# Token-tile order in the gate and final norm of a two-layer decoder, and moved transposes in its dense feed-forward

**Profiler page.** One profiled execution on the slowest core, in us unless ns is written; L12 is line 12 of the kernel. 1 busy time (PEld: TensorE's weight loads), 2 busy tenths in 40 slices (PEclk: granted clock), 3 DMA queues, 4 the chain that ended last, 5 costly groups with the idle time before them and its releaser, 6 DMA issues.

```text
span 1585.4 us, 18326 instructions
## 1 busy us (share of the span) xinstructions
PE 1490.4 (94%) x6972; PEld 1088.7 (69%) x6972; DVE 923.2 (58%) x1146; ACT 791.1 (50%) x962; POOL 39.2 (2%) x51
## 2 busy tenths in 40 slices
PE   6978999999999998979999899998999999999966
PEld 5867778887788887868863588734788446886325
DVE  5665544454669876579950299710998206994015
ACT  4574434443657654467830377601777105783014
POOL 0000000000000251000000000000000000000000
PEclk7998999999999998889999999999999999999998
DMA  7322645554454521099989999999999999999981
GB/s 292 133 93 94 212 159 186 186 181 144 141 189 159 199 80 53 14 370 420 420 341 420 420 420 420 419 414 421 420 419 421 411 420 420 420 420 412 420 347 40
DMA packets 66655, 458.59 MB, mean 289 GB/s; under 512 B 9216, under 2 KB 9728, under 8 KB 11904
## 3 DMA queue, kind: packets, MB, share of 16 engines
q1 hardware_dynamic: 64592, 451.33, 71.3%
q0 software_dynamic: 1008, 4.19, 0.7%
q10 hardware_dynamic: 960, 1.82, 0.3%
HBM read 456.26 MB, written 1.05 MB: 288 GB/s over the span
## 4 chain that ended last, share of the span: by engine, by line
PE 79%; DMA 10%; DVE 5%; ACT 4%; issue 2%; SPq 0%; DVEq 0%; ACTq 0%
PE ps L1969 20%; PE ps L1971 20%; PE ps L1970 20%; PE ps L2508 8%; DMA raw<-in_experts_dram 8%; PE ps L2532 3%; DMA in_aT_lo<-in_experts_dram 2%; PE ps L2194 1%; PE ps L1951 1%; DVE wlo L1249 1%; PE ps L2438 1%; ACT whi L684 1%; DMA raw<-in_panels_dram 1%; PE ps L2363 0%; DVE cv L1587 0%
## 5 line engine op out<-in xcount | busy, mean ns | idle before, releaser
L1249 DVE TENSOR_TENSOR wlo<-raw,whi 128x1024 fp32r<-128x1024 f32 (+2 forms) x192 | 225.8, 1195 | 180.1 <-ACT whi L684 179.2
L684 ACT ACTIVATE whi<-raw 128x1024 fp32r<-128x1024 f32 (+2 forms) x192 | 194.4, 1026 | 210.4 <-PE ps L1971 195.9
L1822 DVE TENSOR_TENSOR wlo<-raw,whi 128x1024 fp32r<-128x1024 f32 x192 | 228.7, 1221 | 55.5 <-ACT whi L1082 50.1
L1082 ACT ACTIVATE whi<-raw 128x1024 fp32r<-128x1024 f32 x192 | 200.3, 1058 | 59.4 <-PE ps L1971 36.5
L1969 PE MATMUL ps<-whi,xe_hi 128*128 128x512 f32 x448 | 177.5, 396 | 9.7 <-DVE wlo L1822 7.4
L1971 PE MATMUL ps<-whi,xe_lo 128*128 128x512 f32 x448 | 176.3, 394 | 0.0
L1970 PE MATMUL ps<-wlo,xe_hi 128*128 128x512 f32 x448 | 176.0, 393 | 0.0
L1969 PE MATMUL ps<-whi,xT_hi 128*128 128x512 f32 (+2 forms) x352 | 142.5, 405 | 11.2 <-DVE xT_lo L1457 4.9
L1970 PE MATMUL ps<-wlo,xT_hi 128*128 128x512 f32 (+2 forms) x352 | 139.8, 397 | 0.0
L1971 PE MATMUL ps<-whi,xT_lo 128*128 128x512 f32 (+2 forms) x352 | 139.7, 397 | 0.0
L1876 DVE TENSOR_TENSOR act_e<-sg_e,ps 128x512 f32<-128x512 f32 (+1 forms) x16 | 9.9, 621 | 222.4 <-PE ps L2508 222.4
(11 more groups left out here) (416 smaller groups left out, 2668.2 us busy)
## 6 DMA issues: line engine op xcount, KB each, us to landing
raw<-in_experts_dram SPq DMA_DIRECT2D x168, 1024.0 KB, 16.9
raw<-in_panels_dram SPq DMA_DIRECT2D x90, 1024.0 KB, 4.9
in_end<-in_experts_dram SPq DMA_DIRECT2D x28, 1024.0 KB, 17.6
in_xT_lo<-in_experts_dram SPq DMA_DIRECT2D x28, 1024.0 KB, 18.0
in_act<-in_experts_dram SPq DMA_DIRECT2D x28, 1024.0 KB, 17.8
hn<-in_experts_dram SPq DMA_DIRECT2D x28, 1024.0 KB, 17.0
in_pT<-in_experts_dram SPq DMA_DIRECT2D x28, 1024.0 KB, 17.0
in_aT_lo<-in_experts_dram SPq DMA_DIRECT2D x28, 1024.0 KB, 17.3
```

Of the source, the lines that this page charges most:

```text
L684: a.activation(whi[:, q % SPL, 0:n, 0:width], raw[:, ring(starts, i) % RAW, k:k + n, 0:width], ACT.Copy).then_inc(hi_done, 1)
L1082: a.activation(whi[:, q % SPL, :, :], panel[:, k:k + HK, :], ACT.Copy).then_inc(s.hi_done, 1)
L1249: v.tensor_tensor(wlo[:, q % SPL, 0:n, 0:width], raw[:, ring(starts, i) % RAW, k:k + n, 0:width], whi[:, q % SPL, 0:n, 0:width], ALU.subtr ...
L1822: v.tensor_tensor(wlo[:, q % SPL, :, :], panel[:, k:k + HK, :], whi[:, q % SPL, :, :], ALU.subtract).then_inc(s.lo_done, 1)
```

**Starting point.**

| | before |
|---|---|
| median of 3 runs | 1583.79 us (1581.98 to 1584.73) |
| the profiled execution: its own time | 1587.34 us |
| the profiled execution: span | 1585.4 us |
| TensorE matmul busy | 1490.4 us (94%) |
| VectorE busy | 923.2 us (58%) |
| ScalarE busy | 791.1 us (50%) |
| mean granted TensorE clock | 0.966 of full |
| chain that ended last | PE 79%, DMA 10%, DVE 5%, ACT 4%, issue 2% |

**Task.**

```python
def even_layer(h, p_i, mix_norm, w_in, ..., ffn_norm, ffn_wg, ffn_wu, ffn_wd, ple_proj, ple_gate_norm, ple_gate):
    ...
    h = h + jnp.concatenate([o_a, o_b], axis=-1) @ w_out          # attention and recurrence
    h = h + swiglu(rmsnorm(h, ffn_norm), ffn_wg, ffn_wu, ffn_wd)  # dense feed-forward, D_FF = 3584
    return ple_add(h, p_i, ple_proj, ple_gate_norm, ple_gate)

def odd_layer(h, p_i, ..., moe_norm, router, exp_wg, exp_wu, exp_wd, ple_proj, ple_gate_norm, ple_gate):
    h = h + ssd_mixer(rmsnorm(h, mix_norm), ...)
    h = h + moe_swiglu(rmsnorm(h, moe_norm), router, exp_wg, exp_wu, exp_wd)  # top 2 of 8 experts
    return ple_add(h, p_i, ple_proj, ple_gate_norm, ple_gate)

def swiglu(h, wg, wu, wd):
    return (jax.nn.silu(h @ wg) * (h @ wu)) @ wd

def ple_add(h, p_i, proj, gate_norm, gate_w):
    emb = (p_i @ proj).astype(F32)
    g = jax.nn.sigmoid((rmsnorm(h, gate_norm) @ gate_w).astype(F32))
    return h + (g * emb).astype(h.dtype)

def rmsnorm(x, g):
    xf = x.astype(F32)
    y = xf * lax.rsqrt(jnp.mean(xf * xf, axis=-1, keepdims=True) + NORM_EPS)
    return (y * g.astype(F32)).astype(x.dtype)

def reference(x, p, ...):          # x (1, 256, 1024), p (2, 1, 256, 256), all float32
    h = x
    ...                            # even_layer, then odd_layer
    return rmsnorm(h, final_norm)
```

**Change tried.** Dense feed-forward: the transposes of piece 0 go to banks 4 and 5, so the gate products of piece 2 no longer wait for banks 0 and 1; the transposes of the last piece are issued before, not behind, the down products of the last but one. Tail: ScalarE and VectorE read the flag and branch before they take the last expert's result, TensorE behind its scatter as before; the scatter signals each token tile by itself; adding, scaling, transposing and splitting go tile by tile; the gate products run in the order (half 0, tile 0), (0, 1), (1, 0), (1, 1); the sigmoid, the embedding add and the squares of the final norm go by half and tile, the squares of half 0 ahead of those of half 1. The line for the rarely needed pass is kept.

```diff
@@ -873,7 +873,7 @@
 
             def aT_part_hi(s, nt, count, j):
                 a.wait_ge(s.aT_ps, count + (j + 1))
-                bank = 0 if nt == 2 else 4 + j % 2
+                bank = (0 if j else 4) if nt == 2 else 4 + j % 2
                 dst = (aT_hi if nt == 2 else ae_hi)[:, j % 2, :, :].rearrange("p k (t c) -> p t k c", t=nt)
                 a.activation(dst, ps[:, bank:bank + nt, :].rearrange("p t (k c) -> p t k c", k=4),
                              ACT.Copy).then_inc(s.aT_hi, 1)
@@ -889,8 +889,9 @@
                 if j:
                     splits(ends[base + FFN_AT["u", j, 1]] + LAG)
                     aT_part_hi(dense, NT, 0, j - 1)
+            splits(ends[base + FFN_AT["d", FCH - 3, 1]] + LAG)
+            aT_part_hi(dense, NT, 0, FCH - 1)
             splits(ends[base + FFN_AT["d", FCH - 2, 1]] + LAG)
-            aT_part_hi(dense, NT, 0, FCH - 1)
             splits(ends[base + NEXP - 2] + LAG)
             turn_hi(2, 0)
             splits(ends[base + NEXP - 1] + LAG)
@@ -1200,7 +1201,6 @@
                         large(main, starts["experts"], NTH[m], m, NTH[m] == 0)
                     else:
                         paired(m)
-                finished(NE - 1)
 
             def rest_act():
                 large(rest, 0, 0, 0, True)
@@ -1212,20 +1212,65 @@
             a.wait_ge(flag_set, 1)
             some = a.value_load(flag[0:1, 0:1], min_val=0, max_val=1)
             with a.If(some != 0):
+                finished(NE - 1)
                 rest_act()
+                a.wait_ge(rest.summed, NE)
+            gate0, gate1 = chunks["o_gate0"], chunks["o_gate1"]
             sent[0] = ends[starts["experts"] + NE * NEXP - 1]
-            splits(ends[chunks["o_gate0"].first])
-            norm(5, scratch)
-            turn_hi(5, 0)
-            turn_hi(5, 1)
+            a.activation(warm[:, 0:1], eps, ACT.Sqrt)
+            splits(ends[gate0.first])
+            finished(NE - 1)
+            splits(ends[gate0.last])
+            group = GROUP["o_ple"]
+            for t in range(NT):
+                a.wait_ge(gate_ple, 3 + t)
+                step(a.activation(scratch, h[:, t, :], ACT.Square, accum_out=stat[:, 0, t:t + 1]))
+                for half in range(2):
+                    a.wait_ge(tp_ps, group + 2 * t + half + 1)
+                    a.activation(xT_hi[:, 4 * half:4 * half + 4, tok(t)],
+                                 ps[:, 4 + 2 * t + half, :].rearrange("p (k c) -> p k c", k=4), ACT.Copy).then_inc(tp_hi, 1)
+            a.activation(stat[:, 1, :], stat[:, 0, :], ACT.Sqrt, scale=1.0 / DM, bias=eps).then_inc(rms, 1)
             preload(ACT.Sigmoid)
-            embed_gate("o", 5, 0)
-            embed_gate("o", 5, 1)
-            a.activation(warm[:, 0:1], eps, ACT.Sqrt)
+
+            def gated_by(half, t):
+
+                c = (gate0, gate1)[half]
+                if t == 0:
+                    a.wait_ge(o_ps, 5 + half)
+                else:
+                    a.wait_ge(half_used, ends[c.last])
+                a.wait_ge(rstd_ready, 6)
+                a.activation(sg[:, half, t, :], ps[:, c.banks + t, 0:WC], ACT.Sigmoid, scale=stat[:, 2, t:t + 1]).then_inc(
+                    chunk_act, 1)
+
+            def final_square(half, t):
+
+                a.wait_ge(gate_ple, 5 + 2 * half + t)
+                ins = a.activation(act[:, half, t, :], h[:, t, half * WC:(half + 1) * WC], ACT.Square,
+                                   accum_out=stat[:, 3 * half, t:t + 1])
+                if half == 0:
+                    ins.then_inc(grms, 1)
+                else:
+                    step(ins)
+
+            def final_root(t):
+
+                a.wait_ge(rstd_ready, 7)
+                a.activation(stat[:, 1, t:t + 1], stat[:, 3, t:t + 1], ACT.Sqrt, scale=1.0 / DM,
+                             bias=stat[:, 0, t:t + 1]).then_inc(rms, 1)
+
+            gated_by(0, 0)
+            splits(ends[gate1.last])
+            gated_by(0, 1)
             for t in range(NT):
-                a.wait_ge(gate_ple, 5 + t)
-                step(a.activation(scratch, h[:, t, :], ACT.Square, accum_out=stat[:, 0, t:t + 1]))
-                a.activation(stat[:, 1, t:t + 1], stat[:, 0, t:t + 1], ACT.Sqrt, scale=1.0 / DM, bias=eps).then_inc(rms, 1)
+                final_square(0, t)
+            for t in range(NT):
+                gated_by(1, t)
+                a.activation(warm[:, t:t + 1], eps, ACT.Sqrt)
+                final_square(1, t)
+                final_root(t)
+                if t == 0:
+                    a.activation(warm[:, 2:3], eps, ACT.Sigmoid)
 
 
         @block.vector
@@ -1504,8 +1549,9 @@
                 prod(dense, NT, ends[u1], j, j)
                 if j:
                     aT_part_lo(dense, NT, j - 1, j - 1)
+            splits(ends[base + FFN_AT["d", FCH - 3, 1]] + LAG)
+            aT_part_lo(dense, NT, FCH - 1, FCH - 1)
             splits(ends[base + FFN_AT["d", FCH - 2, 1]] + LAG)
-            aT_part_lo(dense, NT, FCH - 1, FCH - 1)
             for half in range(2):
                 last = base + NEXP - 2 + half
                 cols = slice(half * WC, (half + 1) * WC)
@@ -1898,9 +1944,6 @@
                         large(main, starts["experts"], NTH[m], m, NTH[m] == 0)
                     else:
                         paired(m)
-                finished(NE - 1)
-                add_result(main, NE, gate_of, RANK[NE - 1])
-                v.wait_ge(main.summed, NE)
 
             def rest_dve():
                 select(rest, slot[:, 1:2], 0)
@@ -1914,26 +1957,69 @@
             main_dve()
             v.wait_ge(flag_set, 1)
             some = v.value_load(flag[0:1, 0:1], min_val=0, max_val=1)
+            last = RANK[NE - 1]
             with v.If(some != 0):
+                finished(NE - 1)
+                v.wait_ge(main.back_ps, NE + 1)
+                add_result(main, NE, gate_of, last)
+                v.wait_ge(main.summed, NE)
                 rest_dve()
-            v.sem_inc(gate_ple, 1)
+                v.memset(gate_of[:, :, last:last + 1], 0.0).then_inc(flag_set, 1)
+                v.wait_ge(flag_set, 2)
+                v.wait_ge(main.y_hi, NE + 1)
+            gate0, gate1 = chunks["o_gate0"], chunks["o_gate1"]
             sent[0] = ends[starts["experts"] + NE * NEXP - 1]
-            v.wait_ge(gate_ple, 3)
-            scaled(5, 0)
-            scaled(5, 1)
-            splits(ends[chunks["o_gate0"].first])
+            splits(ends[gate0.first])
+            finished(NE - 1)
+            splits(ends[gate0.first] + 1)
+            v.wait_ge(gain_in, 16 * 5)
+            group = GROUP["o_ple"]
+
+            def added(t):
+
+                v.wait_ge(main.back_ps, NE + t)
+                v.scalar_tensor_tensor(h[:, t, :], ps[:, 4 + 2 * t:6 + 2 * t, :].rearrange("p b c -> p (b c)"),
+                                       gate_of[:, t, last:last + 1], h[:, t, :], ALU.mult, ALU.add).then_inc(gate_ple, 1)
+
+            def scaled_tile(t):
+
+                v.wait_ge(gate_ple, 3 + t)
+                for half in range(2):
+                    cols = slice(half * WC, (half + 1) * WC)
+                    v.tensor_tensor(hn[:, t, cols], h[:, t, cols], gain[:, cols], ALU.mult).then_inc(hg_ready, 1)
+
+            def low_tile(t):
+
+                for half in range(2):
+                    v.wait_ge(tp_hi, group + 2 * t + half + 1)
+                    at = (slice(None), slice(4 * half, 4 * half + 4), tok(t))
+                    v.tensor_tensor(xT_lo[at], ps[:, 4 + 2 * t + half, :].rearrange("p (k c) -> p k c", k=4), xT_hi[at],
+                                    ALU.subtract).then_inc(tp_lo, 1)
+
+            added(0)
+            scaled_tile(0)
+            added(1)
+            low_tile(0)
+            scaled_tile(1)
+            splits(ends[gate0.last])
+            low_tile(1)
             factor(5)
-            turn_lo(5, 0)
-            turn_lo(5, 1)
-            ple("o", 0)
-            c = chunks["o_gate1"]
-            splits(ends[c.last] + LAG)
-            v.wait_ge(*evacuated(c.number))
-            for t in range(NT):
-                step(v.tensor_tensor(emb[:, t, WC:], emb[:, t, WC:], sg[:, 1, t, :], ALU.mult))
-                v.tensor_tensor(h[:, t, WC:], h[:, t, WC:], emb[:, t, WC:], ALU.add).then_inc(gate_ple, 1)
+
+            def embedded(half, t):
+
+                cols = slice(half * WC, (half + 1) * WC)
+                v.wait_ge(chunk_act, evacuated(chunks["o_emb1"].number)[1] + 2 * half + t + 1)
+                step(v.tensor_tensor(emb[:, t, cols], emb[:, t, cols], sg[:, half, t, :], ALU.mult))
+                v.tensor_tensor(h[:, t, cols], h[:, t, cols], emb[:, t, cols], ALU.add).then_inc(gate_ple, 1)
+
+            embedded(0, 0)
+            splits(ends[gate1.last])
+            embedded(0, 1)
+            v.wait_ge(grms, 4)
+            v.tensor_scalar(stat[:, 0, :], stat[:, 0, :], 1.0 / DM, EPS, ALU.mult, ALU.add).then_inc(rstd_ready, 1)
             v.wait_ge(gain_in, 16 * 6)
```

(56 more changed lines are left out.)

**Predicted.** The prediction took TensorE to bound the dense feed-forward; 8.2 us there plus 5.7 us in the tail made 13.9 us, taken as 13, for a forecast of 1571.0 us, range 1566 to 1578.

**Outcome.** The kernel now needs 1.0% less time.

The changed kernel took 1568.14 us (median of 4 runs, 1566.8 to 1569.35) against 1583.65 us before, also the median of 4. The medians are 15.5 us apart; the ratio of the runs is 0.9898 (16.2 us less), its 95% interval 0.9881 to 0.9915, or 13.5 to 18.8 us less. Predicted were 1571.0 us, 1566 to 1578. The profiled execution took 1566.8 us, its span 1564.5 us.

What follows compares the result with a forecast made beforehand.

Steps and rivals of the forecast that it cites:

- The direction: Whole kernel: faster by over 0.2% with chance 0.94, within 0.2% 0.03, slower 0.03.
- the dense part: Dense feed-forward, TensorE between 150 and 410 us: two gaps and the lower clock behind them go, 8.2 us.
- the tail: From the last expert's result to the end: earlier start, transposes between products and shorter close together give 5.7 us.
- Two waits of 2.4 us go, and 1.7 us of lower clock behind each: Dense feed-forward, before piece 2's gate products and at the last piece: 2 x (2.4 + 1.7) = 8.2 us.
- What is won ahead of the experts moves everything behind: Experts' stage: their transfers start behind routing, so time won ahead of it moves everything; no size of its own.
- The first gate product starts 4.4 us sooner: Tail: transposes start near 1544, products need only eight transposes instead of sixteen and start near 1546.7, 4.4 us sooner.
- the two weight splits ahead of the result: Tail: two weight splits of some 1.2 us each now stand ahead of the last expert's result and its add.
- VectorE's branch, most of 4.8 us, leaves the path: Tail, between add and transposes: VectorE's flag and branch, most of 4.8 us, fall into its wait for the last expert.
- One microsecond goes to transposes between the products: Tail, gate products: transposes that move between the products take back 1 us of the 4.4 us.
- The close gets 2.3 us shorter: Behind the last product, 10.3 us before: one tile's sigmoid, half-row squares and one output instead of two save about 2.3 us.
- The sum, 13.9 us less a microsecond for new small waits: Whole kernel: 8.2 + 5.7 = 13.9 us, taken as 13 because finer handshakes likely bring a new small wait.
- The way to slower: Dense waits only move, splits and TensorE's branch delay transposes, three 1.28 us table loads lengthen the close: 1588 us; slower 0.03.

**Why the prediction was right, and where its tail was too small.**

The direction, the range and the dense part held; the tail was mis-sized. The main cause of the 15.5 us between the medians is twofold: two gaps of TensorE in the dense feed-forward went with the clock loss behind them, 8.3 us by the profile, and the tail from the last expert's product to the end shrank from 50.6 to 41.9 us, 8.7 us. Of these 8.7 us, 4.0 go with ScalarE's and VectorE's branch (moved alone in the kernel before, it made the tail that much shorter), the rest with the order by token tile. In whole executions the dense part alone gave 6.2 us (4.1 to 8.2) and the tail part alone 6.3 us (3.6 to 9.2).

- **Two waits of 2.4 us go, and 1.7 us of lower clock behind each: 8.2 us.** Right. The stage from the first piece's transposes to the router took 464.0 us before and 455.7 after. With the first piece's transposes in other banks and nothing else it took 459.8 us: one wait and one slow stretch less, so each stretch cost 1.7 to 1.8 us beside its wait. Two more waits between 150 and 410 us, of at most 0.5 us each, stood in both kernels. With both edits of the dense feed-forward and nothing else the granted clock was 1.00 behind both old gaps, where it had been 0.59 and 0.58. The Trainium skill, page "TensorE: Matmul & The Clock Gate", Part 1, gives the two levels as 1.2 and 2.4 GHz and 427 and 216 ns from one 512-column product to the next. The profile before shows 0.43 us in the slow stretch, which agrees, and 0.23 us at full clock, slightly more.
- **What is won ahead of the experts moves everything behind.** Right. With only the dense feed-forward changed the expert stage stayed in the span of 871.3 to 874.6 us that all eight profiles show, and nothing was given back there.
- **The first gate product starts 4.4 us sooner.** This step failed by size: it starts 6.7 us sooner (9.6 us behind the last expert's product, 16.3 before). The forecast had the transposes 9.2 us behind that product, and they began 7.2 us behind it. It had two errors. The first was TensorE's own branch, which stays behind the scatter and was charged to the transposes: in the changed kernel TensorE idled only 0.72 us between the two, and began about 0.2 us behind the scaled half that it needed. The second was the two weight splits ahead of the result, counted as a loss. They did delay the scatter, but with the result taken first the scatter started 1.4 us sooner and the first gate product still came at 9.5 us instead of 9.6. VectorE has three splits to do in this stretch in any case, and ahead of the result they fill waits that are otherwise idle. In that run TensorE's branch did show: 2.33 us idle, its transposes about 1.1 us behind their data, while VectorE was still splitting.
- **VectorE's branch, most of 4.8 us, leaves the path.** Right for the old tail. With ScalarE's and VectorE's branch moved ahead there and nothing else, VectorE's pause between add and scaling fell from 4.07 to 0.21 us and the tail from 50.6 to 46.6. ScalarE's branch did not set the path there: in the kernel with only the first piece's banks changed ScalarE paused 2.97 us instead of 4.96, and the first gate product came at 16.3 us as before. Put back into the new tail, both branches, with the table load, the splits and the second tile's add that moved along, made it 4.5 us longer; VectorE's branch was 2.35 us there and ScalarE's 4.95, and both engines were ready for the low parts within 0.33 us of each other. In the changed kernel ScalarE's branch, 5.54 us, is early but still on the path: the chain that ended last runs through it and the first weight split. What it costs there no run shows. The tile order makes the rest of the tail's gain: 46.6 to 41.9 us.
- **One microsecond goes to transposes between the products.** Measured 0.6 us (24.5 for 23.9).
- **The close gets 2.3 us shorter.** Measured 2.5 us (7.8 for 10.3), the same in every kernel with the tile order; the profile shows one tile's sigmoid at 0.69 us instead of 1.27 us for two, squares of half a row, one output of 1.28 us instead of two.
- **The sum, 13.9 us less a microsecond for new small waits.** The stages give 8.3 + 8.7 = 17.0 us. Of new waits one shows in the tail: the one ahead of the scatter grew from 1.48 to 2.86 us by the splits, inside the start that still came out shorter than forecast. The medians give 15.5 us with an interval from 13.5 to 18.8. The 20.9 us between the two profiled spans hold 3.9 us (1.4 + 2.5) that lie in unchanged code.
- **The way to slower** (waits only move, splits and TensorE's branch delay the start, table loads lengthen the close to 1588 us) did not come. One table load stood on the closing chain, 1.28 us, as before; the other loads passed while products ran. The result was delayed by the splits, 1.4 us, but the first gate product hardly.

What stays open: why, in the two profiles with the longest expert stage (874.0 and 874.6 us, the others 871.3 to 873.2), TensorE ran at the lower level for ten microseconds around the router's products (granted clock 0.51 and 0.50, in the six others 0.83).

**What to carry to other kernels.**

A gap on the engine that bounds a stage costs its own length and the slow stretch behind it, here 2.4 + 1.7 us; both can be read from the profile and came back whole when the gap was closed. Where the critical engine waits for data, put the other engines' flag reads and branches into that wait, and size each engine's branch by itself. Before a job is counted as a delay because it stands ahead of another on the same engine, ask whether both have to be done before the next engine can start, and whether the first fills a wait: here moving the splits behind the result was worth 0.1 us. A branch hidden behind another engine's work can still head the critical chain, as ScalarE's did here.

**What the runs showed of the hardware that was not expected.**

- The same flag read and skipped branch cost the engines very different times, and one engine not always the same time. ScalarE idled 4.84 to 5.54 us without any wait in six profiles and 2.97 us in a seventh. VectorE idled 2.35 us in the one profile where no wait mixes in, and 4.04 to 4.11 us in the old tail, where 0.21 us stayed with the branch gone. TensorE idled 0.72 and 0.82 us behind a slow scatter, 2.33 us behind a fast one. The Trainium skill, page "Runtime: NRT & Kernel Launch", section "Instruction fetch mechanics", says that a taken branch whose target lies outside the instruction memory's window has to fetch it by DMA first, and that TensorE's instruction memory is four times as large. The traces have instruction transfers in these pauses, which agrees; that they are the cause is not shown. In three kernels (the changed one, its tail alone, the result taken first) TensorE's transposes began 1.5 us behind the end of such a transfer of 16 KB (changed kernel: begun at 1527.37, 0.93 us long, transposes at 1529.81). In ScalarE's pause there are two, where the 9.4 us before it have one. Queue and kind, packets, MB, share of the DMA engines, in ScalarE's pause of 5.54 us (changed kernel, 1514.4 to 1520) and around TensorE's of 2.33 us (result taken first, 1526 to 1529.3):

```profile
q14 instruction: 2, 0.02, 0.7%
```

```profile
q8 instruction: 1, 0.02, 2.0%
```

- How long TensorE idled ahead of the scatter went with the clock behind it. In the six kernels where it idled 1.41 to 1.49 us the scatter's eight products ran at full clock and took 2.1 us. In the two with the splits ahead of the result it idled 2.80 and 2.86 us, and they took 3.7 and 3.6 us. The scatter before, then the scatter and the first gate products of the changed kernel:

```profile
1536.30:1538.50 2.20, 2.11 (x8) 1.42 (x8) 0.04 (x1) 0.00 (x0) 0.00 (x0) 1.00 0.98 398
```

```profile
1525.40:1529.10 3.70, 3.63 (x8) 2.49 (x8) 2.56 (x4) 0.55 (x2) 0.00 (x0) 0.54 0.21 86
...
1532.20:1535.50 3.30, 3.30 (x8) 2.63 (x9) 2.79 (x4) 0.48 (x2) 0.53 (x1) 0.50 0.01 4
```

The first gate products ran at the lower level before too (granted clock 0.50 from 1551.1 to 1555.1). The tile order shortened the tail without giving it a faster clock, and with a slower one in the scatter.
